# Conv of the queries in two steps, gate transposes one slot later, three transfers later, wide products in the last norm

### What is the reference?

```python
z = rmsnorm(x, g_mix) @ w_in
(aq, ak, av, mq, mk, mv, mo, mi, mf, hq, hf, hi, hg) = jnp.split(z, cuts, axis=-1)
qk, conv_new = causal_conv(jnp.concatenate([mq, mk], -1), conv_buf, conv_w)   # width 4
qk = jax.nn.silu(qk)
ig = mi + gate_b[0]; lf = jax.nn.log_sigmoid(mf + gate_b[1])
h_m, C, n, m = mlstm_chunked(heads(qk[..., :256]), heads(qk[..., 256:]) * 64 ** -0.5, heads(mv), ig, lf, C0, n0, m0)
...
x = x + mix @ w_out
x = x + jnp.square(jax.nn.relu(rmsnorm(x, g_ffn) @ w_up)) @ w_down
y = rmsnorm(x, g_final)          # x * rsqrt(mean(x * x) + eps) * g_final
```

### What does the change do?

The conv of the queries is split by tile: tile 0 stays behind slot mq 1, tile 1 goes behind slot ak (0, 1), and the multiplication by the sigmoid behind hq 0. The part `gates` (14 transposes of gate columns on TensorE, then gate arithmetic on VectorE) goes from behind slot v (0, 1) to behind v (1, 1). The store of C, the store of conv and the load of the cached keys come later in SyncE's list. In the last stage, VectorE multiplies tiles 0 to 5 by g_final while the squares are summed, the scaling by the row factor is done by products of three tiles (two on GpSimd) in place of one tile, and y leaves in three stores, one of them issued by ScalarE, in place of four.

```diff
         @part("conv_q", "dve")
-        def _(dve):
-            for n in range(2):
-                slot_done(dve, own_at("mq", n))
-                conv(dve, Qc[:, n, :], Zq[:, n, :], convw[:, n, :], 135).then_inc(on("q_conv"), 1)
...
+        def _(dve, n):
+            slot_done(dve, own_at("mq", n))
+            conv(dve, Qc[:, n, :], Zq[:, n, :], convw[:, n, :], 135).then_inc(on("q_conv"), 1)
...
         @part("final", "dve")
...
+            dve.wait_ge(on("x2_ready"), 2)
+            for b, js in BANKS[:2]:
+                ins = dve.tensor_tensor(xg2[:, js, :], x1[:, js, :], gfin[:, js].unsqueeze(2).to_broadcast([P, 3, OWN]), ALU.mult)
+            ins.then_inc(on("dve_order"), 1)
+            order["dve_order"] += 1
             dve.wait_ge(on("rms"), 2)
             dve.reciprocal(r3, r3).then_inc(on("x2_ready"), 1)
             dve.wait_ge(on("x2_ready"), 4)
-            for j in range(KD - 2):
-                dve.scalar_tensor_tensor(x1[:, j, :], x1[:, j, :], gfin[:, j:j + 1], r3, ALU.mult, ALU.mult).then_inc(on("y_ready"), 1)
+            dve.wait_ge(on("dve_order"), order["dve_order"])
+            for n, (b, js) in enumerate(BANKS[:2]):
+                dve.tensor_tensor(x1[:, js, :], xg2[:, js, :], r3.unsqueeze(1).to_broadcast([P, 3, OWN]), ALU.mult).then_inc(on("y_ready"), 1)
...
         @part("final", "pool")
-            for j in range(KD - 2, KD):
-                pool.wait_ge(on("x2_scaled"), j - KD + 3)
-                pool.tensor_tensor(x1[:, j, :], xg2[:, j, :], r3, ALU.mult).then_inc(on("x1_squared"), 1)
+            pool.wait_ge(on("x2_scaled"), 2)
+            js = BANKS[2][1]
+            pool.tensor_tensor(x1[:, js, :], xg2[:, js, :], r3.unsqueeze(1).to_broadcast([P, 2, OWN]), ALU.mult).then_inc(on("x1_squared"), 1)
...
         @part("final", "act")
+            act.wait_ge(on("x1_squared"), 2)
+            js = BANKS[2][1]
+            act.dma_start(o_["y"][:, js, :], x1[:, js, :]).then_inc(on("state_out"), 16)
...
         @part("final", "sync")
-            for n in range(4):
-                sp.wait_ge(*((on("y_ready"), 2 * n + 2) if n < 3 else (on("x1_squared"), 3)))
-                sp.dma_start(o_["y"][:, 2 * n:2 * n + 2, :], x1[:, 2 * n:2 * n + 2, :]).then_inc(on("state_out"), 16)
-            sp.wait_ge(on("state_out"), 16 * 15)
+            for n, (b, js) in enumerate(BANKS[:2]):
+                sp.wait_ge(on("y_ready"), n + 1)
+                sp.dma_start(o_["y"][:, js, :], x1[:, js, :]).then_inc(on("state_out"), 16)
+            sp.wait_ge(on("state_out"), 16 * 14)
...
-            ("v", 0, 1): [("gates",), ("wv_split", 2)],
-            ("v", 1, 1): [("silu_keys", 1), ("gate_logs",), ("gate_scan",)],
+            ("v", 0, 1): [("wv_split", 2)],
+            ("v", 1, 1): [("gates",), ("silu_keys", 1), ("gate_logs",), ("gate_scan",)],
...
-            ("mq", 1): [("hgrn_decay", 1), ("conv_q",)],
-            ("ak", 0, 1): [("conv_q_mult",)],
-            ("hq", 0): [("hgrn_prior_T", 0)],
+            ("mq", 1): [("hgrn_decay", 1), ("conv_q", 0)],
+            ("ak", 0, 1): [("conv_q", 1)],
+            ("hq", 0): [("hgrn_prior_T", 0), ("conv_q_mult",)],
...
-            ("ak", 2, 2): [("mlstm_sums", 1), ("mlstm_out",), ("conv_tail",)],
-            ("hg", 1): [("hgrn_scores", 4), ("out_gates",), ("cache_keys",)],
+            ("ak", 2, 2): [("mlstm_sums", 1)],
+            ("hg", 1): [("hgrn_scores", 4), ("out_gates",), ("mlstm_out",), ("conv_tail",)],
...
-            ("aq", 1): [("hgrn_apply", 6), ("hgrn_update", 1), ("masks",), ("q_blocks", 0), ("q_blocks", 1), ("bias_masks", 0)],
+            ("aq", 1): [("hgrn_apply", 6), ("hgrn_update", 1), ("cache_keys",), ("masks",), ("q_blocks", 0), ("q_blocks", 1), ("bias_masks", 0)],
```

More of the change, by code:

```diff
@@ L1141, in _ @@
         @part("conv_q", "dve")
-        def _(dve):
-            for n in range(2):
-                slot_done(dve, own_at("mq", n))
-                conv(dve, Qc[:, n, :], Zq[:, n, :], convw[:, n, :], 135).then_inc(on("q_conv"), 1)
-                dve.tensor_copy(tail[:, n, 0:3], Zq[:, n, P:P + 3])
-                dve.tensor_copy(tail[:, n, 3:6], Zq[:, n, 135:138]).then_inc(on("tail_taken"), 1)
+        def _(dve, n):
+            slot_done(dve, own_at("mq", n))
+            conv(dve, Qc[:, n, :], Zq[:, n, :], convw[:, n, :], 135).then_inc(on("q_conv"), 1)
+            dve.tensor_copy(tail[:, n, 0:3], Zq[:, n, P:P + 3])
+            dve.tensor_copy(tail[:, n, 3:6], Zq[:, n, 135:138]).then_inc(on("tail_taken"), 1)
         @part("conv_q", "act")
-        def _(act):
+        def _(act, n):
             act.wait_ge(on("gate_i_masked"), 1)
             act.wait_ge(on("gate_args"), 1)
-            for n in range(2):
-                act.wait_ge(on("q_conv"), n + 1)
-                act.activation((hm_own, hh_own)[n][:, 0:135], Qc[:, n, :], ACT.Sigmoid).then_inc(on("q_sigmoid"), 1)
+            act.wait_ge(on("q_conv"), n + 1)
+            act.activation((hm_own, hh_own)[n][:, 0:135], Qc[:, n, :], ACT.Sigmoid).then_inc(on("q_sigmoid"), 1)
         @part("conv_q_mult", "dve")
```

### What does the profiler show before the change?

How to read it: one execution, slowest core, us unless ns; L and a number is a source line. 1 busy time by engine, 2 the same in 40 slices (tenths; PEclk the granted TensorE clock), 3 DMA queues, 4 the chain that set the end, 5 groups by cost and what they waited for, 6 DMA issues and landing times.

```text
span 433.8 us, 8460 instructions; the slowest of 8 cores (424.6 to 433.8 us)
## 1 busy us (share of the span) xinstructions
PE 411.2 (95%) x3577; PEld 390.9 (90%) x3577; DVE 183.5 (42%) x463; ACT 121.8 (28%) x232; POOL 40.6 (9%) x76
## 2 busy tenths in 40 slices
PE   3797999999999998999999899999999999999994
PEld 3697998999999998999999787788999999999993
DVE  2585289961201467347625446423521111111114
ACT  4874543642211573241021014210200000000022
POOL 0450000600001015012000003300000000000000
PEclk9999899999999999999999999999999999999999
DMA  6986220005004443343462487999899999985001
GB/s 135 288 254 229 48 102 4 2 0 195 0 2 153 149 116 128 103 143 98 125 133 99 140 307 162 286 308 331 284 328 341 347 314 330 327 292 179 0 2 50
DMA packets 26154, 74.11 MB, mean 171 GB/s; under 512 B 4845, under 2 KB 9545, under 8 KB 25478
## 3 DMA queue, kind: packets, MB, share of 16 engines
q1 hardware_dynamic: 25478, 73.42, 53.3%
q0 software_dynamic: 640, 0.16, 0.2%
HBM read 70.62 MB, written 2.95 MB: 170 GB/s over the span
## 4 chain that ended last, share of the span: by engine, by line
PE 77%; DVE 10%; DMA 7%; SPq 3%; issue 1%; ACT 1%; DVEq 0%
PE PS L1887 13%; PE PS L1926 13%; PE PS L417 10%; PE PS L419 9%; PE PS L418 9%; PE PS L477 6%; DMA wv_raw<-in_wv 5%; PE PS L1819 4%; DVE conv_k L735 2%; DMA ring<-in_w 1%; SPq L580 1%; DMA rstd_rows<-rstd_by_token 1%; DVE conv_q L726 1%; DVE squares_sum L721 1%; PE PS L1642 1%
## 5 line engine op out<-in xcount | busy, mean ns | idle before, releaser
L417 PE MATMUL PS<-wv_high,x_low 128*128 128x384 f32 (+1 forms) x168 | 55.7, 331 | 1.9 <-DVE wv_low L653 1.8
L419 PE MATMUL PS<-wv_high,x_high 128*128 128x384 f32 (+1 forms) x168 | 54.3, 323 | 0.0
L418 PE MATMUL PS<-wv_low,x_high 128*128 128x384 f32 (+1 forms) x168 | 54.3, 323 | 0.0
L1887 PE MATMUL PS<-x_scaled,weights 128*128 128x132 f32 x400 | 49.0, 276 | 0.6 <-DVE x L1854 0.6
L1887 PEld LDWEIGHTS PS<-x_scaled,weights 128*128 128x128 f32 x400 | 46.8, 190 | 0.7 <-DVE x L1854 0.7
L1906 DVE TENSOR_TENSOR hidden<-hidden_relu,mlp_factor 128x132 f32<-128x132 f32 x32 | 9.5, 297 | 86.5 <-ACT hidden_relu L1895 86.5
L419 PE MATMUL PS<-x_high,ring_high 128*128 128x384 f32 (+1 forms) x144 | 46.0, 319 | 0.0
L418 PE MATMUL PS<-x_low,ring_high 128*128 128x384 f32 (+1 forms) x144 | 45.8, 318 | 0.0
L1926 PE MATMUL PS<-hidden,weights 128*128 128x132 f32 x368 | 45.2, 276 | 0.3 <-issue 0.3
L1926 PEld LDWEIGHTS PS<-hidden,weights 128*128 128x128 f32 x368 | 43.2, 190 | 0.5 <-issue 0.5
L477 PE MATMUL PS<-x_own,ring 128*128 128x132 f32 (+1 forms) x320 | 39.9, 278 | 3.2 <-DVE keys L533 2.1
(11 more groups left out here) (413 smaller groups left out, 662.9 us busy)
## 6 DMA issues: line engine op xcount, KB each, us to landing
weights<-in_w SPq DMA_DIRECT2D x56, 512.0 KB, 8.8
ring<-in_w SPq DMA_DIRECT2D x30, 512.0 KB, 4.8
late_slot<-in_w SPq DMA_DIRECT2D x8, 512.0 KB, 9.0
x_raw<-in_x SPq DMA_DIRECT2D x7, 514.0 KB, 12.5
wv_raw<-in_wv SPq DMA_DIRECT2D x2, 1536.0 KB, 11.1
ak_slot<-in_w SPq DMA_DIRECT2D x4, 512.0 KB, 6.5
cache_keys_T<-in_cache_k_T SPq DMA_DIRECT2D x1, 1792.0 KB, 11.5
cache_values<-in_cache_v SPq DMA_DIRECT2D x1, 1792.0 KB, 10.3
```

The costliest lines, as they stand in the source:

```text
L417: pe.matmul(out, ll, rh, start=(n == 0), stop=False)
L418: pe.matmul(out, lh, rl_, start=False, stop=False)
L419: mm = pe.matmul(out, lh, rh, start=False, stop=(n == len(terms) - 1))
L1887: mm = pe.matmul(PS[:, f % AHEAD, 0:OWN], w[:, k], xg2[:, k, :], start=(k == 0), stop=(k == KD - 1))
```

### How fast was the old version?

| what | us |
|---|---|
| time, median of 3 runs (range) | 436.97 (435.52 to 437.75) |
| the profiled execution: its time / its span, slowest core | 435.55 / 433.8 |
| spans of the eight cores | 424.6 to 433.8 |
| TensorE busy | 411.2 (95% of the span) |
| VectorE / ScalarE / GpSimd busy | 183.5 / 121.8 / 40.6 |
| TensorE's share of the chain that ended last | 77% |
| VectorE's share of that chain | 10% |
| the stores of C and of conv issued by SyncE, at | 241.57 and 241.96 |

### What happened to the run time?

The kernel now needs 0.71% more time.

| what | before | after |
|---|---|---|
| time, median of 20 executions | 436.89 | 440.0 |
| ratio to before, 95% interval | | 1.0071 (1.0049 to 1.0092) |
| profiled execution: span of the slowest core | 433.8 | 436.7 |
| spans of the eight cores, mean | 429.6 | 431.9 |

Some executions of any kernel here ran slower with a lower granted clock on cores of one die (four of the twenty after the change; of the four of the last experiment those of 446.9 and 450.2 us), and the ratios leave them out.

A forecast was written before the change was run, and what follows sets the result against it. The prediction took TensorE to bound the kernel. Conv minus 1.2, ring load minus 1.0, end minus 1.0 and gates plus 1.5 summed to minus 1.7 us, so 435.3 us, range 433.6 to 437.0.

The forecast's parts named there:

- The cached keys compete with the masks, I expect slack there: Loads before attention: the later cached keys compete with the masks; slack was expected, and the sum has no term for it.
- strongest way to a slower kernel: Late cached keys delay masks and first attention scores by 3 to 4 us, transposes cost 1.7 us: about 439.5 us.
- The transposes add 1.5 us to TensorE's path: Gates: one slot later the 14 transposes directly follow a product and add their own time to TensorE's path, plus 1.5 us.
- Conv in two steps: Conv of the queries: with one conv behind the eviction of ak (0, 1), TensorE goes on at once, minus 1.2 us.
- ring load: Transfers: the load goes ahead of the stores of C and conv, so TensorE's wait for it goes, minus 1.0 us.
- A third one: The second wait on the line of the ak (0, 1) eviction, 0.8 us, is elsewhere and stays.
- The end comes 1.0 us earlier: Last stage: wide products, and two store issues on SyncE and one on ScalarE, bring the end 1.0 us earlier.
- a wide product of three tiles: Last stage: at 0.53 us each, from additions of three tiles, two end about 1.1 us after the reciprocal.
- The sum: Whole kernel: minus 1.2, minus 1.0, minus 1.0, plus 1.5 is minus 1.7 us, so 435.3 us.

The follow-up runs named there:

- the last experiment: Changed kernel with the masks' loads issued ahead of the cached keys: 433.32 and 433.47 us, beside 435.29 to 437.55 us of the kernel before.

### Why was the prediction wrong?

The forecast was 435.3 us, a little faster; measured were 440.0 us, a ratio of 1.0071 (1.0049 to 1.0092). The main cause of the loss is the later load of the cached keys, which then stood directly ahead of the masks in SyncE's queue. With that load alone put back the kernel took 434.01 us, ratio 0.9928. The masks landed 10.5 us after their issue on the slowest core; TensorE had to wait up to 2.6 us for the first attention weights, and on four of eight cores its clock then stood at half for 7 to 10 us. With this load alone moved in the kernel before, the time was 440.16 us, ratio 1.0057 (1.0035 to 1.0079). With the two neighbours exchanged, the masks ahead of the cached keys, the wait was gone from every core and two executions took 433.3 and 433.5 us.

- **"The cached keys compete with the masks, I expect slack there."** This is the step that failed. The prediction named the collision, as its strongest way to a slower kernel, and priced it at 3 to 4 us of delay, but gave it no term in the sum and left the slack unmeasured. The delay was of that size (from the issue of the last mask to GpSimd's start 6.9 us before and 10.0 us after, in the mean of the cores); the slack was some 2 us and did not hold it. It could be read from the kernel before: on core 5, which was the slowest after the change, GpSimd had the first head masked by 257.6 us and VectorE took it up at 259.52 us, behind TensorE's scores. So 1.9 us were free there, and 1.4 to 2.3 us on the eight cores. From the issue of the last mask to GpSimd's start it then took 4.1 us more (6.5 us before, 10.6 us after, same core), and that issue itself stood 0.6 us nearer to TensorE's scores (9.1 us ahead of their end before, 8.5 us after): VectorE took up the first head about 3 us late. The load put at nothing cost 1.4%, about 6 us of the kernel's time.
- **"The transposes add 1.5 us to TensorE's path."** Right in kind, too small: twice that was lost. With the gates alone put back the changed kernel went from a ratio of 1.0071 to 0.9989 to the kernel before, about 3.6 us; in a kernel with the cached keys put back, the later gates cost 0.7%, about 3.1 us. The 14 transposes did land on the path with 1.69 us. The wait that they had filled was now an idle one of 1.0 to 3.0 us, and on seven of eight cores the clock fell to half behind it. On core 5 the granted clock was 0.79 between 68 and 76 us, which is an estimated 1.7 us lost (8 us times 0.21).
- **"Conv in two steps: minus 1.2 us; ring load: minus 1.0 us."** Right, and more came. Both waits vanished on every core that had them. A third one, 0.8 us for the eviction of a key slot on three cores, which was forecast to stay, went too. How much each of the two moves brought was not measured apart: with the cached keys alone moved in the kernel before, the wait for the ring load had already fallen from up to 1.1 us to at most 0.5, and the third wait was gone. The stage that holds them, from the transposes of the gate stack to the last own slot, fell from 165.2 to 167.6 us on the eight cores to 163.5 to 163.7 us, 2.8 us in the mean.
- **"The end comes 1.0 us earlier."** Right: the time from the last down product to the end fell from 8.8 to 7.9 us. One step inside it was not: a wide product of three tiles was put at 0.53 us each, by the additions. That was a mean of two additions of three tiles (0.57 us) and one of two (0.42 us); of the wide products the first took 0.57 us and the second 1.11 us, on every core, so they ended 1.6 us after the reciprocal and not 1.1. Both overlap a product on GpSimd (1.13 us); why only the second is long was not found out.
- **The sum.** The gains were put at 3.2 us together; with the gates and the cached keys both put back the kernel took 430.92 us, 1.4% or some 6.3 us less than before. The traces show 3.7 us of that, 2.8 us in the middle of the kernel and 0.9 us at the end, and the rest was not isolated. Nothing in the sum had the clock as the price of a new idle time, and that was about half of the loss at the gates (1.7 us on core 5) and, on core 5, more than half of the loss at the attention: from the last own slot to the MLP it took 50.7 us in place of 43.7, of which 2.6 us are the wait and about 4.4 us the clock, at 0.50 for 9 us. The way to a slower kernel was priced at 439.5 us, near the 440.0 measured, but partly by luck: the keys cost about 6 us and the gates about 3, more than the 3 to 4 and 1.7 us in it, and the larger gains made up for it.

### What carries over to other kernels?

A load moved out of the way of one transfer stands in the way of another: before moving it, look in the trace for what is issued just behind its new place, how many us that takes to land, and how long before its need the consumer starts. Exchanging the two neighbours was enough here. An idle time of TensorE of 1.5 to 3 us cost more than itself when the clock fell behind it (2.6 us made 7.0); so small work that fills an unavoidable wait, like these 14 transposes, is free where it is and dear one place further on.

### What did the runs show of the hardware?

- A short idle time of TensorE could bring the clock down to 0.50, the 1.2 GHz level, for 7 to 10 us with TensorE busy, but its length alone did not decide it. At the attention stage of the changed kernel, where the first attention weights come late, the clock fell behind waits of 1.5, 2.1, 2.2 and 2.6 us, and not behind 0.5, 0.7, 0.9 and 1.9 us; with the keys alone moved in the kernel before, it fell behind one of 1.4 us and not behind one of 2.5 us. What the chip looks at beside the length was not found out. In these two kernels the stage took 48.1 to 51.2 us where it fell, and 44.4 to 46.8 us where it did not.
- The order of two neighbouring loads in one queue counted: from the issue of the small one to the start of the engine that needs it took 9.5 to 10.6 us on the eight cores with a load of 1.8 MB issued 3 to 4 us ahead of it, and 5.4 to 7.5 us with that load right behind it.
